# Chunk decays of a hybrid decoder layer: scale and bias inside ScalarE's exponential, the causal mask behind it

### What does this kernel compute?

```python
b = jnp.cumsum(fc, axis=1)
dlog = b[:, :, None, :] - b[:, None, :, :] + ic[:, None, :, :]
dlog = jnp.where(causal[None, :, :, None], dlog, -jnp.inf)
m_inter = b + m[:, None, :]
m_t = jnp.maximum(m_inter, jnp.max(dlog, axis=2))
dmat = jnp.exp(dlog - m_t[:, :, None, :])
scores = jnp.einsum('bthd,bshd->btsh', qc, kc) * dmat
```

### Which lines change?

ScalarE now waits for the broadcast g itself and computes exp(-g + a) in four activations, one per head, since a is a bias of one value per partition and so differs from head to head. GpSimd's subtraction is gone. Its mask now comes behind the exponential, waits for it, and fills with zero. VectorE's product waits for the mask. Order and place of the calls on each engine stay.

```diff
             def expo(i):
-                act.wait_ge(*POOL.at('D', i))
-                act.activation(out=gbc[i % 2], in_=gbc[i % 2], func=AF.Exp).then_inc(*ACT.up('E', i))
-
+                act.wait_ge(*k['gbc%d' % (i % 2)].at('g', i))
+                for h in range(4):
+                    act.activation(out=gbc[i % 2][:, h, :], in_=gbc[i % 2][:, h, :], func=AF.Exp, scale=-1.0, bias=tokq[:, 0, i, h:h + 1]).then_inc(*ACT.up('E', i))
+
+            act.wait_ge(*ACT.at('out', 'gq'))
             expo(0)
...
             def weigh(i):
                 dve.wait_ge(*PE.at('S', i))
-                dve.wait_ge(*ACT.at('E', i))
+                dve.wait_ge(*POOL.at('D', i))
...
             def decay(i):
-                pool.wait_ge(*k['gbc%d' % (i % 2)].at('g', i))
+                pool.wait_ge(*ACT.at('E', i))
                 g = gbc[i % 2]
-                step(pool.tensor_tensor(out=g, in0=tokq[:, 0, i, :].unsqueeze(2).broadcast_to([128, 4, 128]), in1=g, op=ALU.subtract))
-                pool.affine_select(out=g, in_=g, pattern=[[0, 4], [1, 128]], compare_op=ALU.is_ge, fill=-1.0e30, base=0,
+                pool.affine_select(out=g, in_=g, pattern=[[0, 4], [1, 128]], compare_op=ALU.is_ge, fill=0.0, base=0,
                                    channel_multiplier=-1).then_inc(*POOL.up('D', i))
```

### What did one profiled run look like?

One profiled execution on the slowest core, in us unless ns is written; L12 is line 12 of the kernel. 1 busy time (PEld: TensorE's weight loads), 2 busy tenths in 40 slices (PEclk: granted clock), 3 DMA queues, 4 the chain that ended last, 5 costly groups with the idle time before them and its releaser, 6 DMA issues.

```text
span 975.8 us, 16106 instructions; the slowest of 8 cores (963.0 to 975.8 us)
## 1 busy us (share of the span) xinstructions
PE 850.9 (87%) x5000; PEld 442.9 (45%) x5081; DVE 562.4 (58%) x980; ACT 325.2 (33%) x707; POOL 226.4 (23%) x274
## 2 busy tenths in 40 slices
PE   0697999877777787999899999999999997999993
PEld 0343545533434344445554544545454454454441
DVE  3464234666756557767565765666665642556763
ACT  2433236433334344642221111211111132446552
POOL 1000028644334112110110010101000004264563
PEclk9889999989988899999999999999999999899998
DMA  7750144316135482122153051514118041011111
GB/s 182 185 148 14 33 84 104 110 44 163 42 110 109 144 144 74 44 65 44 45 90 84 23 109 44 130 44 112 41 32 163 1 88 44 20 47 65 68 75 78
DMA packets 18867, 79.15 MB, mean 81 GB/s; under 512 B 2770, under 2 KB 3538, under 8 KB 14562
## 3 DMA queue, kind: packets, MB, share of 16 engines
q0 software_dynamic: 4464, 29.91, 17.1%
q1 hardware_dynamic: 14322, 48.21, 14.9%
HBM read 94.97 MB, written 13.08 MB: 111 GB/s over the span
## 4 chain that ended last, share of the span: by engine, by line
PE 74%; DVE 10%; issue 6%; DMA 5%; ACT 2%; POOL 1%; DVEq 0%; ACTq 0%; POOLq 0%; SPq 0%
PE psum L332 71%; DVE arena L931 2%; DMA arena<-w_in 2%; DMA arena<-sC 2%; DMA arena<-xT 2%; PE psum L529 1%; DVE arena L1060 1%; DVE arena L1028 1%; DVE arena L1027 1%; DVE arena L1079 1%; DVE arena L1140 1%; DMA arena<-w_pp 1%; DVE arena L1045 1%; ACT arena L828 1%; PE psum L485 1%
## 5 line engine op out<-in xcount | busy, mean ns | idle before, releaser
L332 PE MATMUL psum<-arena 128*128 128x512 bf16 (+4 forms) x4347 | 813.9, 345 | 52.2 <-DVE arena L931 19.1
L332 PEld LDWEIGHTS psum<-arena 128*128 128x128 bf16 (+1 forms) x4428 | 400.4, 100 | 435.0 <-issue 87.6
L1128 DVE TENSOR_TENSOR arena<-arena,psum 128x512 f32<-128x512 f32 x240 | 160.3, 685 | 39.1 <-PE psum L332 38.9
L853 ACT ACTIVATE arena<-psum 128x512 f32<-128x512 f32 (+2 forms) x160 | 82.0, 515 | 296.7 <-PE psum L332 283.2
L1165 DVE TENSOR_TENSOR arena<-arena,psum 128x512 bf16<-128x512 f32 (+2 forms) x160 | 92.3, 584 | 132.0 <-ACT arena L853 130.2
L1374 POOL DMA_DIRECT2D arena<-w_down x8 | 4.4, 546 | 284.3 <-DVE arena L1120 153.0
L828 ACT ACTIVATE arena<-arena 128x1024 bf16<-128x1024 f32 x45 | 47.3, 1050 | 56.5 <-POOL arena L1444 48.0
L1444 POOL TENSOR_TENSOR arena<-arena 128x512 f32<-128x512 f32 (+1 forms) x38 | 47.0, 1258 | 15.5 <-DVE arena L1236 15.4
L1140 DVE SCALAR_TENSOR_TENSOR arena<-arena 128x1024 bf16<-128x1024 f32 x30 | 39.4, 1313 | 17.2 <-POOL arena L1393 13.5
L931 DVE SCALAR_TENSOR_TENSOR arena<-arena 128x512 bf16<-128x512 f32 (+3 forms) x64 | 31.9, 570 | 24.3 <-ACT arena L657 24.3
L839 ACT ACTIVATE arena<-psum 128x1024 bf16<-128x1024 bf16 x30 | 30.4, 1016 | 36.1 <-PE psum L529 36.1
(11 more groups left out here) (190 smaller groups left out, 580.6 us busy)
## 6 DMA issues: line engine op xcount, KB each, us to landing
arena<-w_up POOLq DMA_DIRECT2D x8, 1024.0 KB, 10.4
arena<-w_down POOLq DMA_DIRECT2D x8, 1024.0 KB, 9.0
arena<-sC SPq DMA_DIRECT2D x16, 512.0 KB, 4.3
yT<-arena SPq DMA_DIRECT2D x15, 512.0 KB, 2.6
arena<-xT SPq DMA_DIRECT2D x6, 1024.0 KB, 8.1
arena<-xR SPq DMA_DIRECT2D x3, 2048.0 KB, 10.1
arena<-gscr SPq DMA_DIRECT2D x16, 256.0 KB, 3.6
sCo<-arena SPq DMA_DIRECT2D x8, 512.0 KB, 2.7
```

The source lines that it names most:

```text
L332: inst = pe.matmul(out, l, r, start=(i == 0), stop=(i == len(pairs) - 1))
L853: act.activation(out=rtmp[i % 2][:, 0:n], in_=Pf(banks.of('up', fb, fc, tb))[:, 0:n], func=AF.Relu).then_inc(*ACT.up('relu', i))
L1128: dve.tensor_tensor(out=xr(t)[:, hs], in0=xr(t)[:, hs], in1=Pf(banks.of(*key, t, half)), op=ALU.add).then_inc(*DVE.up('out', *key, t, half))
```

### How fast was the old version?

| | before |
|---|---|
| time, median of 3 runs | 976.71 us (973.94 to 981.26) |
| the profiled execution: its time | 977.4 us |
| its span on the slowest core | 975.8 us |
| TensorE (PE) busy | 850.9 us, 87% |
| VectorE (DVE) busy | 562.4 us, 58% |
| ScalarE (ACT) busy | 325.2 us, 33% |
| GpSimd (POOL) busy | 226.4 us, 23% |
| share of the chain that ended last | PE 74%, DVE 10%, issue 6%, DMA 5%, ACT 2%, POOL 1% |

### What did the forecast say?

In the chunk loop VectorE's serial chain was taken to hold up TensorE, with room on GpSimd and ScalarE. Small terms summed to 0 to 4 us, likely under 1, giving 977 us, between 969 and 985 us.

### What happened to the run time?

New time over old: 1.0119, so slower.

| | before | after |
|---|---|---|
| time, median (lowest to highest) | 976.87 us (973.94 to 981.26, 6 runs) | 989.28 us (987.79 to 990.92, 6 runs) |
| ratio to before, 95% interval | | 1.0119 [1.0092, 1.0147] |
| span of the profiled execution, slowest core | 975.8 us | 987.5 us |
| chunk loop: first to last product of decays and scores, median of 8 cores | 173.3 us | 187.4 us |
| span outside that stretch, median of 8 cores (median core span minus the line above) | 796.3 us | 795.1 us |

The change made the kernel 12.4 us slower, and the profile puts that into the chunk loop alone: the loop grew by 14.1 us on the median core, the rest did not. Medians here count every run, ratios only the undisturbed ones, so the two can differ a little.

A forecast was written before the change was run, and what follows sets the result against it.

The forecast's parts named there:

- one chunk's lead taken for all: Chunk loop: decays ready at about 249.7 to 249.9 us, 1.5 us before VectorE's product, which waits for neither exponentials nor mask.
- late exponentials: Rival: ScalarE late in most chunks, VectorE waits 1.3 us more in each of 16; 998 us; slower by over 1%: 0.12.
- The first chunks: Start of the chunk loop: these chunks have no lead and may lose 1.3 us once.
- Beside VectorE's convolution steps, at worst 0.18 us: Chunk loop: the mask now falls beside VectorE's convolution steps, at worst 0.18 us x 16, or 3 us.
- The subtraction: GpSimd, chunk loop: removing 1.17 us each, about 19 us over 16 chunks, gives nothing back, as GpSimd would have waited.
- Four activations: ScalarE, chunk loop: 1.24 us at most against 0.61 us; 0.6 us more per chunk, 10 us in all, with gaps available.

### Why was the prediction wrong?

The prediction was 977 us (969 to 985 us) and no change; the kernel took 989.28 us, 1.2% more. The main cause is that in four of the ten chunks from 6 on (6, 9, 12 and 15, the late chunks below), and in the first ones of the loop, ScalarE reaches the exponential only when VectorE is ready for its product, so the mask and the longer exponential that now stand between them are waited for: in a late chunk VectorE's product begins 2.20 us after the exponential's start instead of 0.79 us. With the exponential moved ahead of the step's last dense part, all instructions of the change kept, the kernel took 975.51 us, 1.0009 [0.9973, 1.0045] of before; with the old form in just those four chunks it took 979.49 us.

**The step that failed: one chunk's lead taken for all.** The prediction read that the exponential begins at 247.79 us and the product at 251.42 us, a lead of 3.6 us, and concluded that the product would wait for neither exponentials nor mask. That was so in chunk 10, and in chunks 0, 5, 7, 8, 11, 13 and 14. But the program's order makes three kinds of chunks: the dense work is cut into 48 parts, three to a step, and in steps 4, 7, 10 and 13 the last part ends with the convolution's input, a product made on VectorE that ScalarE then scales. There ScalarE waits for VectorE, and its exponential starts 0.05 us after the start of VectorE's last operation of the step. The trace of before had it: in chunk 12 the exponential ran from 274.83 to 275.44 us, and the product began at 275.62 us, after a wait of 0.68 us. The lead was used up before the change, so all that was added was paid. The prediction named late exponentials as its rival, in most of the 16 chunks and at 1.3 us each, and gave 12 chances in 100 to all that is slower by over 1%; the product waited for the mask in eight chunks, 1.41 us more in each of the four late ones. The first chunks, put at 1.3 us once, were too small a term: from product to product the steps ahead of chunks 1 to 4 grew by 0.6 to 2.4 us each.

**"Beside VectorE's convolution steps, at worst 0.18 us": the right kind, the wrong operation.** The prediction had the mask slow a convolution step by 0.18 us. It is not the mask that falls there in the late chunks but what GpSimd does behind it. The mask, waiting for ScalarE, holds the power and the query scaling back, the scaling lands on VectorE's convolution step, and that takes 1.27 us instead of 0.95 us. With the mask left ahead of the exponential and the four activations kept, the same step took 0.74 us.

**TensorE's clock was left out.** In chunk 12 the 1.41 + 0.32 us lengthen TensorE's gap from 2.99 to 4.73 us, and in the stretch behind the gap the granted clock is 0.50 instead of 0.66; it takes 5.60 instead of 4.92 us, 0.68 us more. With only the mask moved the gap was 4.09 us, the clock 0.50 and the stretch 5.60 us as in the full change; with only the four activations the gap was 3.44 us, the clock 0.67 and the stretch 5.19 us. Chunk 12 therefore costs about 1.41 + 0.32 + 0.68 = 2.4 us. The last term isn't the same in every chunk and core: behind chunk 9's gap of 4.77 us the changed kernel ran at 0.50 on four cores and at 0.66 to 0.68 on the other four. On the slowest cores chunk 5 to chunk 15 took 9.3 us more (141.19 against 131.93 us): the four waits of 1.41 us and the steps behind the first three (0.75, 1.03 and 1.00 us longer, product to product) make 8.4 us of it. Chunks 0 to 5 give the other 5.1 us of the loop.

**Which half did it.** With the mask behind a single 128x512 exponential and the subtraction kept, the time was 984.02 us and the loop 9.5 us longer; with the four activations and the mask still ahead, 975.71 us and the loop 3.2 us longer. The mask's place is the larger part. In the loop the halves nearly add up to the 14.1 us of the whole; in time they don't (6.6 us more and 1.7 us less, against 12.4 us), and the reason for that stays open.

**What was right.** The subtraction gave nothing back: GpSimd's busy time fell by 16.8 us, and with the late starts gone as well the time still only equals that of before within its interval. Four activations were put at 1.24 us at most; they took 1.26 us, 0.386 us each with overlap. The Trainium skill, "ScalarE: Activation LUTs" (section "What ACT_TABLE_LOAD costs"), gives 280 ns + 0.833 ns per element for an activation with a bias from a [128,1] operand, and 186 ns + 0.833 ns with immediates: 387 and 613 ns as estimates by that page, where the traces show a median of 386 and 614 ns; the page's overlap of 93 ns makes 1.27 us for four, again an estimate, where the trace shows 1.26 us.

### What carries over to other kernels?

An engine's slack is that of the chunk with the least of it: before an operation is put behind another on the way to a consumer, list the distance from producer to consumer for every iteration, since a schedule that deals out filler work in thirds makes iterations of different kinds. An operation made to wait on another engine also holds all that stands behind it in its own queue, and that work lands somewhere else. If the moved work is to be free, move the producer's place in its program as well: here one call put a few lines earlier took the whole loss away. And hold a wait's named releaser against the program: in the trace of before, 0.68 us of wait in each of four chunks stood under a TensorE product that VectorE doesn't wait for, which hid that the exponential was late there already.

### What did the runs show of the hardware?

The cost of GpSimd's overlap with VectorE is large and selective. A 128x512 float32 scalar-tensor-tensor on VectorE (a convolution step), both tensors from SBUF, took 0.74 us with GpSimd idle. Where it began while GpSimd's 128x512 bf16 product was already running, it took 0.95 us with 0.39 us of that product beside it, 1.27 us with 0.72 us and 1.45 us with 0.90 us: about the overlap less 0.2 us was added. Where the step began first, it kept its time and GpSimd's operation got longer: in the run with the exponential moved ahead a step took 0.74 us, and the GpSimd product that began 0.13 us behind its start took 1.63 us instead of 1.16 us; in the changed kernel a step took 0.75 us, and the mask that began 0.34 us behind its start took 0.90 us instead of 0.64 us. VectorE's product of decays and scores, which reads one operand from PSUM, took 0.69 us even where that GpSimd product lay beside all of it. The Trainium skill, "GPSIMD Engine Reference" (section "1. Specifications"), says that the engine's SBUF interfaces are shared with VectorE, with contention where the VectorE instruction has two SBUF inputs; the trace agrees with that.

TensorE's clock made a small step in a wait dearer, but not each time. In chunk 12, after gaps of 2.99 and 3.44 us, the next 5 us ran at 0.66 and 0.67; after 4.09 and 4.73 us they ran at 0.50, and the four transposes at the front of that stretch took 0.58 us instead of 0.38 us. So there 1.1 us of added wait (2.99 to 4.09 us) cost 0.7 us more behind it. In the same run, the one with the mask moved alone, the gaps of 4.09 and 4.10 us in chunks 6 and 15 were followed by 0.66: between 4.09 and 4.77 us the length of the gap alone doesn't say which clock follows.
